# Layer kernel on eight cores: the shift product of the last feed-forward part moved ahead, gates and up projections in 512 columns per instruction, and the last two weight units by output halves

**Profiler page.** One profiled execution on the slowest core, in us unless ns is written; L12 is line 12 of the kernel. 1 busy time (PEld: TensorE's weight loads), 2 busy tenths in 40 slices (PEclk: granted clock), 3 DMA queues, 4 the chain that ended last, 5 costly groups with the idle time before them and its releaser, 6 DMA issues.

```text
span 575.7 us, 8846 instructions; the slowest of 8 cores (571.9 to 575.7 us)
## 1 busy us (share of the span) xinstructions
PE 558.0 (97%) x3298; PEld 444.1 (77%) x3298; DVE 298.9 (52%) x480; ACT 172.8 (30%) x237; POOL 44.5 (8%) x45
## 2 busy tenths in 40 slices
PE   3799999999999999999999999999999999999997
PEld 2588888888888888888888888987968987566664
DVE  1899676686686677653221221574368865241111
ACT  5333532222322322321211211543372444221000
POOL 2000000000000000000000000514943000000000
PEclk9999999999999999999999999999999999999999
DMA  8998766977977977873555453119694479999995
GB/s 230 326 332 285 218 190 227 316 234 252 312 241 236 318 226 256 262 227 139 181 194 211 171 184 141 73 35 314 229 297 171 139 248 313 338 339 347 345 348 182
DMA packets 24665, 138.54 MB, mean 241 GB/s; under 512 B 2864, under 2 KB 3120, under 8 KB 12592
## 3 DMA queue, kind: packets, MB, share of 16 engines
q1 hardware_dynamic: 24624, 137.99, 72.5%
HBM read 137.71 MB, written 0.26 MB: 240 GB/s over the span
## 4 chain that ended last, share of the span: by engine, by line
PE 86%; DMA 8%; SPq 4%; DVE 1%; issue 1%; ACT 0%; DVEq 0%; ACTq 0%
PE ps L1154 20%; PE ps L1156 20%; PE ps L1155 20%; PE ps L1356 9%; DMA ring<-stream 6%; SPq L377 3%; PE ps L1210 3%; PE ps L1214 2%; PE ps L1218 2%; DMA h<-xT 2%; PE ps L1318 2%; PE ps L1320 2%; PE ps L1319 2%; PE ps L1456 1%; PE ps L1380 0%
## 5 line engine op out<-in xcount | busy, mean ns | idle before, releaser
L838 DVE TENSOR_TENSOR w_lo<-raw,w_hi 128x2048 fp32r<-128x2048 f32 x29 | 66.5, 2293 | 116.0 <-ACT w_hi L570 116.0
L1154 PE MATMUL ps<-n_hi,w_hi 128*128 128x512 f32 x312 | 121.4, 389 | 0.0
L1155 PE MATMUL ps<-n_lo,w_hi 128*128 128x512 f32 x312 | 121.4, 389 | 0.0
L1156 PE MATMUL ps<-n_hi,w_lo 128*128 128x512 f32 x296 | 115.1, 389 | 0.0
L570 ACT ACTIVATE w_hi<-raw 128x2048 fp32r<-128x2048 f32 x29 | 55.4, 1910 | 80.7 <-PE ps L1156 80.5
L1154 PE MATMUL ps<-mid,w_hi 128*128 128x512 f32 (+1 forms) x208 | 74.4, 358 | 0.0
L1155 PE MATMUL ps<-mid,w_hi 128*128 128x512 f32 (+1 forms) x208 | 74.1, 356 | 0.0
L1156 PE MATMUL ps<-mid,w_lo 128*128 128x512 f32 (+1 forms) x208 | 74.1, 356 | 0.0
L1154 PEld LDWEIGHTS ps<-n_hi,w_hi 128*128 128x128 f32 x312 | 58.6, 188 | 12.2
L1155 PEld LDWEIGHTS ps<-n_lo,w_hi 128*128 128x128 f32 x312 | 58.6, 188 | 12.0
L786 DVE SCALAR_TENSOR_TENSOR ada_ring<-ada_ring,sc 128x1024 f32<-128x1024 f32 x56 | 66.2, 1221 | 1.4 <-DMA ada_ring<-ada_rest 1.3
(11 more groups left out here) (259 smaller groups left out, 678.6 us busy)
## 6 DMA issues: line engine op xcount, KB each, us to landing
ring<-stream SPq DMA_DIRECT2D x58, 1024.0 KB, 14.1
ada_ring<-ada_rest SPq DMA_DIRECT2D x56, 512.0 KB, 8.3
raw<-up SPq DMA_DIRECT2D x18, 1024.0 KB, 7.7
raw<-down SPq DMA_DIRECT2D x11, 1024.0 KB, 5.7
slab<-ada_head SPq DMA_DIRECT2D x7, 1024.0 KB, 21.8
first_raw<-first_up SPq DMA_DIRECT2D x8, 512.0 KB, 21.5
h<-xT SPq DMA_DIRECT2D x4, 512.0 KB, 8.1
ring<-xv SPq DMA_DIRECT2D x2, 912.0 KB, 5.3
```

Of the source, the lines that this page charges most:

```text
L838: v.tensor_tensor(w_lo[u % 2][:], raw[u % 2][:], w_hi[u % 2][:].bitcast(F32), ALU.subtract).then_inc(lo_done, 1)
L1154: pe.matmul(dst, whi, xhi, start=first, stop=False, skip_group_check=True)
L1155: pe.matmul(dst, whi, xlo, start=False, stop=False, skip_group_check=True)
L1156: return pe.matmul(dst, wlo, xhi, start=False, stop=last, skip_group_check=True)
```

**Starting point.**

| | us |
|---|---|
| Median of 3 runs | 580.31 (579.24 to 580.75) |
| The profiled execution, its own time | 577.34 |
| Its span on the slowest core (core 5) | 575.7 |
| Spans of the 8 cores | 571.9 to 575.7 |
| TensorE matmul, busy | 558.0 (97%) |
| VectorE, ScalarE, GpSimd, busy | 298.9, 172.8, 44.5 |
| DMA, mean over the span | 241 GB/s |

**Reference program.**

```python
h = h + 0.5 * gt1 * swiglu(modulate(rmsnorm(h, g_ffn1), sh1, sc1), w1_ffn1, w3_ffn1, w2_ffn1)
n = modulate(rmsnorm(h, g_mix), sh2, sc2)
q_sb, k_sb, v_sb, q_d, k_d, v_d, q_i, k_i, w_i = split(n @ w_in)
y_sb = stick_breaking_attention(q_sb, k_sb, v_sb) @ w_proj_sb
y_d = dsa_attention(rmsnorm(q_d), rmsnorm(k_d), v_d, q_i, k_i, w_i) @ w_proj_dsa
g_sb, g_d = split(sigmoid(n @ w_gate + b_gate))
h = h + gt2 * ((g_sb * y_sb + g_d * y_d) @ w_out)
h = h + 0.5 * gt3 * swiglu(modulate(rmsnorm(h, g_ffn2), sh3, sc3), w1_ffn2, w3_ffn2, w2_ffn2)
# swiglu(x, w1, w3, w2) = (silu(x @ w1) * (x @ w3)) @ w2
```

**Change tried.** The first unit half's shift product now runs ahead of `turn_out(1)` and of the wait for `own_x`, and the plain product takes its place behind; the counts of `w_used` move with it. The weights of the gates and of the up projection (but its first 256 columns of w1 and w3) lie in another order in the stream, so that `own_pair` has 512 columns for each of its two matmuls where it had 256, on one block of activations; up projections are worked through in five groups of four units, in place of ten of two, with tiles twice as wide for Silu, product, transposes and copy. In the down projection, the last four unit halves (two units), where it were the last two (one unit), go first all through the first output half, then all through the second. The amount of weights, their number of transfers and the order of use stay.

```diff
 
 UP_PAIRS = KF // 2
 UNITS1 = 3 * UP_PAIRS
+DOUBLES = UP_PAIRS // 2
 FIRST_RING = 6
 SLOT = 2048
 HALF_SLOT = SLOT // 2
...
         kn = sb("kn", [P, NB, 2, HD], at=sc_at)
         qd2 = sb("qd2", [P, NT, 2 * OWN], F32R, at=sc_at)
         ki = sb("ki", [P, NB, 2, HD], at=nt_at + 2048)
-        silu_tok = sb("silu_tok", [OWN, 2, 256], at=sc_at + 2048)
-        mid_tok = sb("mid_tok", [OWN, 2, 256], at=h_at + 10240)
+        silu_tok = sb("silu_tok", [OWN, 2, S], at=sc_at)
+        mid_first = sb("mid_first", [OWN, 256], at=h_at + 10240)
+        mid_tok = sb("mid_tok", [OWN, 2, S], at=h_at)
         h_tok = sb("h_tok", [P, S], at=h_at + 12288)
         gate_tok = sb("gate_tok", [P, S], at=h_at + 14336)
         stage = sb("stage", [P, 2, 256], at=nt_at)
...
 
             act.wait_ge(n2_step, 9)
             a.activation(silu_first[OWN:P, :], up_tok[0:OWN, :], ACT.Silu).then_inc(u_silu, 1)
-            for j in range(1, UP_PAIRS):
-                act.wait_ge(w_used, 2 * V_U + 4 * j + 4)
-                if j >= 2:
-                    act.wait_ge(u_mul, j - 1)
-                a.activation(silu_tok[:, j % 2, :], ps[0:OWN, j % 2, 0:256], ACT.Silu).then_inc(u_silu, 1)
+            for q in range(DOUBLES):
+                act.wait_ge(w_used, 2 * V_U + 8 * q + 12)
+                if q >= 2:
+                    act.wait_ge(u_mul, q)
+                a.activation(silu_tok[:, q % 2, :], ps[0:OWN, 1 - q % 2, :], ACT.Silu).then_inc(u_silu, 1)
 
         @block.vector
         def _(dve):
...
             v.scalar_tensor_tensor(out=up_tok[:], in0=ps[:, 0, 0:256], scalar=rstd_tok[:], in1=shift_tok[:], op0=ALU.mult,
                                    op1=ALU.add).then_inc(n2_step, 1)
 
-            for j in range(UP_PAIRS):
-                dve.wait_ge(u_silu, j + 1)
-                if j >= 2:
-                    dve.wait_ge(u_turned, j - 1)
-                if j == 0:
-                    dve.wait_ge(n2_step, 9)
-                    v.tensor_tensor(mid_tok[:, 0, :], silu_first[OWN:P, :], up_tok[OWN:P, :], ALU.mult).then_inc(u_mul, 1)
-                else:
-                    v.tensor_tensor(mid_tok[:, j % 2, :], silu_tok[:, j % 2, :], ps[OWN:P, j % 2, 0:256], ALU.mult).then_inc(u_mul, 1)
-                dve.wait_ge(u_turned, j + 1)
-                v.tensor_copy(mid_own[:, 2 * j:2 * j + 2, :],
-                              ps[:, (2, 5)[j % 2], 0:2 * OWN].rearrange("p (k q) -> p k q", q=OWN)).then_inc(u_mid, 1)
+            dve.wait_ge(u_silu, 1)
+            dve.wait_ge(n2_step, 9)
+            v.tensor_tensor(mid_first[:], silu_first[OWN:P, :], up_tok[OWN:P, :], ALU.mult).then_inc(u_mul, 1)
+            dve.wait_ge(u_turned, 1)
+            v.tensor_copy(mid_own[:, 0:2, :], ps[:, 2, 0:2 * OWN].rearrange("p (k q) -> p k q", q=OWN)).then_inc(u_mid, 1)
+            for q in range(DOUBLES):
+                dve.wait_ge(u_silu, q + 2)
+                if q >= 2:
+                    dve.wait_ge(u_turned, q)
+                v.tensor_tensor(mid_tok[:, q % 2, :], silu_tok[:, q % 2, :], ps[OWN:P, 1 - q % 2, :], ALU.mult).then_inc(u_mul, 1)
+                dve.wait_ge(u_turned, q + 2)
+                v.tensor_copy(mid_own[:, 4 * q + 2:4 * q + 6, :],
+                              ps[:, (5, 2)[q % 2], 0:4 * OWN].rearrange("p (k q) -> p k q", q=OWN)).then_inc(u_mid, 1)
 
             dve.wait_ge(tok_done, 2)
             for c in range(2):
...
                         between[i]()
                     own_half(2 * v0 + i, 2 * i, 2 * n - 1, ps[:, bank, c0:c0 + 256], x, ready)
 
+            def gate_part(v0, bank, ks):
+
+                for k in ks:
+                    pe.wait_ge(*arrived(2 * v0 + k))
+                    w = raw_half(2 * v0 + k)
+                    own_pair(ps[:, bank, :], n_own[:, k, :], (w[:, 0:S], w[:, S:2 * S]), k == 0, k == KD - 1).then_inc(w_used, 1)
+
             def turn(src, bank, c0, done):
 
                 for t in range(2):
...
             xv_products(0)
             xv_products(1)
             pe.wait_ge(staged, 2)
-            group(V_G0, 4, 7, 0, n_own, None, {2: turn_ki})
+            gate_part(V_G0, 7, range(2))
+            turn_ki()
+            gate_part(V_G0, 7, range(2, 4))
 
             def indexer():
                 pe.wait_ge(ki_lo_done, 1)
...
 
             pe.wait_ge(q_std, 2)
             turn(stage[:, 0, :], 3, 256, q_turned)
-            group(V_G1, 4, 7, 256, n_own, None, {2: indexer})
+            gate_part(V_G0, 7, range(4, 6))
+            indexer()
+            gate_part(V_G0, 7, range(6, 8))
             pe.wait_ge(qsb_done, 2)
             pe.wait_ge(qn_done, 1)
             turn(qn, 3, 0, qd_t)
...
             logits(2)
             logits(3)
             pe.wait_ge(lg_done, 2)
-            group(V_GD, 4, 3, 0, n_own)
+            gate_part(V_GD, 3, range(4))
             pe.wait_ge(a_done, NB)
             for t in range(NT):
                 for b in range(NB):
...
                 for b in range(NB):
                     ins = pe.transpose(ps[:, PT_BANKS[t], b * P:(b + 1) * P], logit[:, t, b * P:(b + 1) * P], ident[:])
                 ins.then_inc(p_t, 1)
-            group(V_GD + 2, 4, 3, 256, n_own)
+            gate_part(V_GD, 3, range(4, 8))
             pe.wait_ge(pT_done, NT)
             pe.wait_ge(vd_done, 2)
             for b in range(NB):
...
                 if last is not None:
                     ins.then_inc(last, 1)
 
+            first_up(0, True, None)
+            turn_out(1)
             pe.wait_ge(n2_step, 1)
-            first_up(0, False, None)
-            turn_out(1)
+            first_up(0, False, w_used)
             first_up(1, False, None)
-            first_up(0, True, w_used)
             first_up(1, True, w_used)
             square_sums()
             first_up(2, True, None)
...
             ins.then_inc(rstd_turned, 1)
 
 
-            def turn_middle(j):
-                pe.wait_ge(u_mul, j + 1)
-                if j >= 2:
-                    pe.wait_ge(u_mid, j - 1)
+            def turn_first():
+                pe.wait_ge(u_mul, 1)
                 for t in range(2):
-                    ins = pe.transpose(ps[:, (2, 5)[j % 2], t * OWN:(t + 1) * OWN], mid_tok[:, j % 2, t * P:(t + 1) * P],
+                    ins = pe.transpose(ps[:, 2, t * OWN:(t + 1) * OWN], mid_first[:, t * P:(t + 1) * P], ident[0:OWN, 0:OWN])
+                ins.then_inc(u_turned, 1)
+
+            def turn_double(q):
+                pe.wait_ge(u_mul, q + 2)
+                if q >= 1:
+                    pe.wait_ge(u_mid, q)
+                for t in range(4):
+                    ins = pe.transpose(ps[:, (5, 2)[q % 2], t * OWN:(t + 1) * OWN], mid_tok[:, q % 2, t * P:(t + 1) * P],
                                        ident[0:OWN, 0:OWN])
                 ins.then_inc(u_turned, 1)
 
-            for j in range(1, UP_PAIRS):
-                if j >= 2:
-                    pe.wait_ge(u_mul, j - 1)
-                group(V_U + 2 * j, 4, j % 2, 0, own_n, (lambda k: (n2_step, 6 + k // 4)) if j == 1 else None)
-                turn_middle(j - 1)
+            for q in range(DOUBLES):
+                if q >= 1:
+                    pe.wait_ge(u_mul, q)
+                for k in range(KD):
+                    if k == 4:
+                        if q == 0:
+                            turn_first()
+                        else:
+                            turn_double(q - 1)
+                    hu = 2 * V_U + 4 + KD * q + k
+                    pe.wait_ge(*arrived(hu))
+                    if q == 0 and k % 4 == 0:
+                        pe.wait_ge(n2_step, 6 + k // 4)
+                    w = raw_half(hu)
+                    own_pair(ps[:, 1 - q % 2, :], own_n[:, k, :], (w[:, 0:S], w[:, S:2 * S]), k == 0, k == KD - 1).then_inc(w_used, 1)
 
             def down_half(c, k, w):
 
...
 
             for k in range(KF):
                 if k == 2:
-                    turn_middle(UP_PAIRS - 1)
+                    turn_double(DOUBLES - 1)
                 hu = 2 * V_D + k
-                pe.wait_ge(*arrived(hu))
-                if k % 2 == 0:
-                    pe.wait_ge(u_mid, k // 2 + 1)
+                if k < KF - 4:
+                    pe.wait_ge(*arrived(hu))
+                if k == 0:
+                    pe.wait_ge(u_mid, 1)
+                elif k % 4 == 2:
+                    pe.wait_ge(u_mid, (k - 2) // 4 + 2)
                 w = raw_half(hu)
-                if k < KF - 2:
+                if k < KF - 4:
                     for c in range(2):
                         ins = down_half(c, k, w)
                     ins.then_inc(w_used, 1)
             for c in range(2):
-                for k in (KF - 2, KF - 1):
+                for k in range(KF - 4, KF):
+                    if c == 0:
+                        pe.wait_ge(*arrived(2 * V_D + k))
                     ins = down_half(c, k, raw_half(2 * V_D + k))
                 ins.then_inc(down_own, 1)
 
...
 
```

(9 more changed lines are left out.)

**After the run.** The edit hardly moved the run time (+0.37%).

The changed kernel takes 582.02 us, the kernel before 580.31 us (medians of 13 executions each). The ratio is 1.0037, with a 95% interval of 1.0026 to 1.0048. So the change costs 1.7 us by the medians and about 2.1 us by the ratio. The forecast was 580.8 us (579.3 to 582.0), with a difference within 0.3% as the likely outcome.

What follows compares the result with a forecast made beforehand. The prediction took the DMA weight stream to bound the kernel's late part. It summed -0.3 to 0 us from earlier frees and +0.9 behind the last landing to about +0.5 on 580.3, giving 580.8 us, range 579.3 to 582.0.

Steps and rivals of the forecast that it cites:

- no difference: Whole kernel: changed and earlier kernel within 0.3% of each other, chance 0.73; slower by over 0.3% had 0.14.
- turn into longer waits at the end: End of the weight stream: both TensorE savings only make it arrive earlier at a saturated stream and wait longer there.
- eight more records behind the last landing: Second output half after the last landing: sixteen records left instead of eight, costing 0.9 us ahead of the last multiplication.
- the stream is the limit: Behind 400 us, mostly behind 500: units limited by DMA, at share 0.99 and 344 GB/s, with TensorE caught up.
- way to the other side: End of the timed executions: TensorE, not the stream, ends last, giving 578.2 us; faster by over 0.3% had chance 0.13.
- 1.4 us of narrower issue: TensorE's matmul issue: a saving that, with 0.8 us, comes out whole if TensorE ends last, for 578.2 us.
- At most 0.3 us: Before 480 us, where transfers still have gaps: only time freed there can pull the stream forward, by this much.
- -0.3 to 0 and +0.9: Sum of the forecast: -0.3 to 0 us from earlier frees, +0.9 us behind the last landing, given as about +0.5.

**Why the prediction was wrong.**

Forecast were 580.8 us (579.3 to 582.0) and a difference within 0.3%; measured were 582.02 against 580.31 us, a ratio of 1.0037 (1.0026 to 1.0048): at the edge of the range, and beyond the noise the other way from "no difference".

**The main cause.** In the changed kernel TensorE comes to the end of the weight stream in short bursts of matmuls with waits between them. On five of eight cores of the profiled execution its granted clock then falls to 0.50, and the 24 matmul records that are left behind the last landing take 4.5 to 5.4 us instead of 2.83. In all 13 executions 61 of 102 undisturbed cores had a mean clock under 0.998. With idle stretches filled by matmuls that nothing reads, the same kernel is only 0.32 us (0.00 to 0.65) over the kernel before, where the change itself is 1.85 us (1.21 to 2.48) over it on the same chip. So about 1.5 of the 1.85 us (0.89 to 2.16) are clock, or a little more, as the added matmuls may themselves end late on some cores. How much of the 1.7 to 2.1 us of the result is clock was not measured in the same way; the two shares need not be the same.

**The step that failed** is the sentence that the time saved on TensorE further ahead (by the shift product moved up and by wider matmuls) will "turn into longer waits at the end", taken as free, with 0.9 us for the eight more records behind the last landing. The waits did come, 5.6 us in place of 1.1 on the slowest core. But the prediction kept the pace of the rows before, 0.1125 us for a record at granted clock 1.00, for matmuls that now stand behind those waits, and these ran at up to 0.225 us for a record (5.40 us for 24).

**What stood: eight more records behind the last landing, 0.9 us.** 24 records take 2.81 us where 16 take 1.95, 0.86 us more, as long as the clock is full. With the last two units by output halves as the only change, the kernel was 0.65 us slower (0.16 to 1.21). Its chain shows 4.00 us from the last landing to the end of the last addition, where the kernel before had 3.52: 0.86 us more for the records, and 0.36 less from the landing to the first matmul.

**A term that was missing: 0.36 us from how the waits are placed.** The rewritten last loop has one semaphore wait ahead of the first matmul on the last unit, where the kernel before has three. Matmuls start 0.14 us after the landing and not 0.50. The prediction had not seen this.

**What stood: on the cores that end last the stream is the limit, and earlier matmuls don't shorten it.** The 0.8 us in which TensorE waited for the scaled rows (own_x) are gone, and the 160 records of 512 columns took 35.6 us where 320 of 256 took 36.7. Still the rate from 480 to 560 us was 333 to 338 GB/s in the changed kernel's first profile and 336 to 343 on the undisturbed cores of the experiments, where it was 339 to 341 before. The prediction's way to the other side, that TensorE and not the stream ends last, held only where it doesn't count (its 578.2 us also took 1.4 us of narrower issue from no row; the records show 1.1): in the profile of the kernel before TensorE had no wait for the stream on cores 0, 3, 4 and 6, and on the later core of each pair it had.

**"At most 0.3 us" from the earlier parts is not refuted.** The kernel with 512 columns, and the last unit alone by output halves, was 0.86 us faster than before (0.34 to 1.38), and with the shift product first as well 0.63 us (0.21 to 1.10); the shift product adds nothing that these runs can tell. But both have the new placing of the waits, seen as 0.37 us in the chain behind the landing. What is left, 0.5 and 0.3 us, is not clear of 0.3 or of nothing.

**Where the sum came near by luck.** Its terms, -0.3 to 0 and +0.9, add up to +0.6 to +0.9 us, and it says +0.5. With the 0.36 us taken off they give +0.2 to +0.6, and the changed kernel with its clock held measured +0.21 and +0.32 us. So the number for full clock came out about right through a slip and a missing term that worked the same way.

**Neither part did it alone.** 512 columns and the shift product first, with the last unit alone by halves, left 3.3 us of waits on one core but 16 records between each two waits and 16 at the end; 2 of 24 cores had a mean clock under 0.998, like before. Halves alone left up to 1.9 us of waits on an undisturbed core; 1 of 20 cores. Together, 19 of 32. That the halves thin the work out just ahead of the last landing (8 records stand between the last two waits, and the last wait is 2.5 us on the slowest core) while the other parts add waits before it is the likely reason, argued and not shown.

**What to carry to other kernels.**

Where a stream of weights is the limit, time that TensorE saves isn't neutral: it turns into waits, and waits between short bursts can take the granted clock of just those matmuls that stand behind the last landing. Work that can be done ahead of the last landing should be done there, because it shortens what follows and fills the wait; here one unit by output halves was better than two. Look also at how many waits stand between the last landing and the first matmul that uses it. And look at each core's granted clock and at the duration of the same closing piece on all cores: the mean over a span, 0.994, looks like nothing and was 2.6 us at the end.

**What was not expected of the hardware.**

The clock went neither by the longest single wait nor by their sum. In the profiled execution of the changed kernel core 4 waited 0.88 and then 2.76 us and did its last 24 records in 2.81 us. Core 1 and core 7 had nearly the same waits, and core 7 needed 5.39 us. Core 1 (start us, us, what, in brackets the wait before), then core 7:

```profile
564.50 1.95 PE L1359 MATMUL ps<-ring,mid_own 128*64 128x256 f32 x16 [0.83 <-DMA ring<-stream]
568.24 1.08 PE L1359 MATMUL ps<-ring,mid_own 128*64 128x256 f32 x8 [1.79 <-DMA ring<-stream]
570.73 2.81 PE L1359 MATMUL ps<-ring,mid_own 128*64 128x256 f32 x24 [1.41 <-DMA ring<-stream]
```

```profile
564.24 1.95 PE L1359 MATMUL ps<-ring,mid_own 128*64 128x256 f32 x16 [0.91 <-DMA ring<-stream]
567.93 1.08 PE L1359 MATMUL ps<-ring,mid_own 128*64 128x256 f32 x8 [1.74 <-DMA ring<-stream]
570.39 5.39 PE L1359 MATMUL ps<-ring,mid_own 128*64 128x256 f32 x24 [1.38 <-DMA ring<-stream]
```

So two cores with the same program and nearly the same waits end up on different sides. Why is open. The slowest of eight sets the time.

Semaphore waits in a row cost time behind the event that ends last, even where all but the first have nothing to wait for: from the landing to the first matmul it was 0.14 us with one wait, 0.24 with two (0.39 in the kernel with 512 columns without the shift product first, which is open), and 0.50 with three.
